# Attention: the reciprocals of the last step's sums and their wide copy, moved between the two masked sums of a step

## The chip, the cores and the metric

One core of a Trainium2 chip runs the whole kernel. The metric is the device time of one execution in microseconds; the kernel before took 997.19 us (median of three runs). Engines are named as in the profile: PE is TensorE (PEld its weight loads), DVE is VectorE, ACT is ScalarE, POOL is GpSimd, SP issues DMAs.

## The reference, cut to what matters

Two residual layers on 1024 tokens of width 1024. The even layer runs, side by side, a sparse softmax attention of 8 heads (head width 64, the 256 best keys of each query by an indexer) and a gated linear attention (GLA). The odd layer is a gated recurrence. The change lies in the softmax attention:

```python
logits = jnp.einsum('bthd,btkhd->bthk', qb, k_sel).astype(jnp.float32) * dh ** -0.5
logits = logits + jnp.moveaxis(bias, -1, -2)
logits = jnp.where(valid[:, :, None, :], logits, -jnp.inf)
p = jax.nn.softmax(logits, axis=-1).astype(v.dtype)
return jnp.einsum('bthk,btkhd->bthd', p, v_sel)
...
a_out = a_out.reshape(b, s, A_WIDTH) * jax.nn.silu(ag)
...
mix = jnp.concatenate([a_out, g_out], axis=-1) @ even_w_out[e]
```

The kernel doesn't gather the chosen keys. It adds a mask (0 for a chosen key, a large negative number for the others) to full rows of logits, exponentiates them, and divides the product with the values by the sum of the exponentials afterwards.

## The kernel before, in words

Each engine has its own hand-written list of instructions, and semaphores tie the lists together; no scheduler or planner moves anything. An engine that waits holds up everything behind it in its list.

Attention is done in 32 steps (`NW`), numbered n: head pair p = n // 8, query block qb = n % 8 of 128 tokens. A step handles two heads, e = 0 and 1, over w = (qb + 1) * 128 keys. The lists run in a loop over a, in which a part belongs to step a, a part to step a-1 and a part to step a-2:

- TensorE, step a: `head_logits(a)` for both heads (L1867 to L1869; it waits until both masked sums of step a-1 are done), then for each group of up to four key blocks of step a-1 `turn` (transposes of the exponentials, L2010) and behind each group one quarter of a projection of a later head pair (`pair_part`, L1755 to L1757), then `spread_inverse(a-1)` (L2018: the transpose of `rl`, which is what brings the inverse sums of step a-1 into the layout of the result), then `weigh(a-1)` (L2026, the products with the values), then the projection quarters that are left. The table of projection quarters per step is 4, 4, 2, 2, 2, 2, 0, 0 for each of the first three groups of eight steps and 4, 4 in steps 24 and 25; so 14 steps (6, 7, 14, 15, 22, 23 and 26 to 33) have none. In steps 28 to 31 two transposes of the GLA result (`turn_gla`, L2039) are in this list too: one in front of `spread_inverse`, one behind `weigh`.
- VectorE, step a: the scaling of projections that have ended (L1505, L1511), `attended(a-2)` (L1545 or L1547, and L1548: result times inverse), `inverses(a-1)` (L1535, a reciprocal of the two sums of each row, and L1536, a copy that spreads them to a tile `rl` of 128 x 128), `masked(a, 0)`, `masked(a, 1)`. A masked sum adds mask and bias to the logits in PSUM, writes them to `prob` and finds the row's maximum (L1523, two instructions); L1529 negates the maximum. In steps 28 to 31 `gate_b`, a product of a transposed GLA piece with its gate (L1560), stands between the two masked sums, and another one behind `attended`.
- ScalarE, step a: copies of the transposes of step a-1 to SBUF (L1116), then the exponentials of step a (L1104), which also give the sums that `inverses` reads.
- GpSimd, step a: `near_bias(a, 1)` (L795: the near keys' position bias for head 1 is added into the mask in place, once head 0's masked sum has read it), `near_bias(a+1, 0)`, then in some steps a weight tile's low part (L679; L670 for the output weights in steps 26 to 33) and, in steps 4 to 7, the rescaling of the GLA output (L783), which is loaded and stored by SP between two pieces.

So one step's masked sum of head 1 waits for GpSimd, which waits for head 0's masked sum. `inverses(n)` waits for both exponentials of step n, and `spread_inverse(n)` waits for `inverses(n)`. The core of the wait on TensorE:

```python
def spread_inverse(n):
    pe.wait_ge(rl_ready, n + 1)
    if n:
        pe.wait_ge(out_done, n)
    pe.transpose(ps[:, 7, P:2 * P], rl[:, n % 2, :, :], ident[:, :]).then_inc(rl_full, 1)
```

Of the kernel before, what the change touches and what calls it, by code (L numbers as in the profile page):

```python
# [56 lines left out]
def pieces(w):  # L57

    return (1, w) if w <= HALF else (2, w // 2)
# [26 lines left out]
def build(nc, x, x_cols, pre_cols, index_w, rel_bias, pre_norm, post_norm, even_w_in, even_gate_w2, gate_b2, even_w_out,  # L86
# [66 lines left out]
    def mask_of(qb):  # L153
        return score_of(qb) if qb in QBS else low_mask[:, qb * P:(2 * qb + 1) * P]
# [278 lines left out]
    NW = PAIRS * NT  # L433
# [16 lines left out]
    def buffer_of(n, e):  # L450

        return 2 * e + n % 2

    def column_of(n, e):

        return n % 2 * 2 + e
# [3 lines left out]
    def pieces_at(a):  # L460

        return (2 * (a - 28), 2 * (a - 28) + 1) if 28 <= a < 28 + len(B_PIECES) // 2 else (None, None)
# [827 lines left out]
    def _(dve):  # L1290
        steps = Tally(dve_step)

        def own(ins):

            steps(ins)
            dve.wait_ge(dve_step, steps.n)
# [203 lines left out]
        def scale_pair_result(p, f):  # L1500
            hf, j = divmod(f, 2)
            dve.wait_ge(proj_full, nth_product("pair", p, f) + 1)
            if 4 * p + f >= 2:
                dve.wait_ge(proj_free, low_count("pair", p, f) - 2)
            dve.tensor_tensor(scaled[:, f % 2, :], ps[:, PAIR_BANK(p, f), :], inv_rms[:, hf * HALF:(hf + 1) * HALF], ALU.mult).then_inc(pair_scaled, 1)  # L1505

        def low_pair_result(p, f):
            hf, j = divmod(f, 2)
            cols = slice(hf * HALF, (hf + 1) * HALF)
            dve.wait_ge(proj_high, len(FIRST) + 4 * p + f + 1)  # L1510
            dve.scalar_tensor_tensor(qkL[p % 2][:, j, cols], scaled[:, f % 2, :], LOGIT_SCALE[j], qkH[p % 2][:, j, cols].bitcast(F32),  # L1511
                                     ALU.mult, ALU.subtract).then_inc(proj_free, 1)

        def masked(n, e):
            i, c, qb = buffer_of(n, e), column_of(n, e), n % NT
            w = (qb + 1) * P
            banks, wb = pieces(w)
            b = S_BANK[e]
            dve.wait_ge(s_full[e], n + 1)
            dve.wait_ge(near_ready, 2 * n + e + 1)  # L1520
            if n >= 2:
                dve.wait_ge(turn_full, 2 * blocks_of[n - 2][-1] + e + 1)
            dve.tensor_tensor_reduce(out=prob[:, i, 0:w].rearrange("p (b w) -> p b w", b=banks),  # L1523
                                     in0=ps[:, b:b + banks, 0:wb],
                                     in1=mask_of(qb).rearrange("p (b w) -> p b w", b=banks),
                                     scale=1.0, scalar=NEG, op0=ALU.add, op1=ALU.max,
                                     accum_out=mx[:, c:c + 1]).then_inc(s_masked[e], 1)
            dve.wait_ge(s_masked[e], n + 1)
            dve.tensor_scalar(nmx[:, c:c + 1], mx[:, c:c + 1], -1.0, None, ALU.mult).then_inc(max_ready[e], 1)  # L1529

        def inverses(n):
            c = column_of(n, 0)
            for e in range(2):
                dve.wait_ge(exp_done[e], n + 1)
            own(dve.reciprocal(inv, lsum[:, c:c + 2]))  # L1535
            dve.tensor_copy(rl[:, n % 2, :, :], inv.unsqueeze(2).to_broadcast([P, 2, A_DIM])).then_inc(rl_ready, 1)  # L1536

        def attended(n):
            p, qb = divmod(n, NT)
            dve.wait_ge(rl_full, n + 1)  # L1540
            dve.wait_ge(pv_done, 2 * (blocks_of[n][-1] + 1))
            toks = slice(qb * P, (qb + 1) * P)
            if p:
                dve.wait_ge(a_gate_in[qb // 4], 16 * p)
                own(dve.tensor_tensor(rl_wide[:, :], ps[:, 7, P:2 * P], a_gate[:, toks], ALU.mult))  # L1545
            else:
                own(dve.tensor_copy(rl_wide[:, :], ps[:, 7, P:2 * P]))  # L1547
            dve.tensor_tensor(mixT[:, p, toks], ps[:, 7, 0:P], rl_wide[:, :], ALU.mult).then_inc(out_done, 1)  # L1548

        def gate_first_pair():  # L1550
            dve.wait_ge(a_gate_0_in, 16)
            dve.wait_ge(out_done, NT)
            dve.tensor_tensor(mixT[:, 0, :], mixT[:, 0, :], a_gate_0[:, :], ALU.mult).then_inc(a_gated, 1)

        def gate_b(i):
            j, hf = B_PIECES[i]
            cols = slice(hf * HALF, (hf + 1) * HALF)
            dve.wait_ge(b_gate_in[j], 16)
            dve.wait_ge(b_turned, i + 1)
            dve.tensor_tensor(mixT[:, KD // 2 + j, cols], ps[:, 0, :], mixT[:, KD // 2 + j, cols], ALU.mult).then_inc(b_gated, 1)  # L1560
# [23 lines left out]
        for a in range(NW + 3):  # L1584
            for p, f in ended:
                if ended[p, f] == a - 1:
                    scale_pair_result(p, f)
            if a == 0:
                for hf in range(2):
                    dve.wait_ge(gate_out[hf], 16 * KD)  # L1590
            if a == 2 * NT + 2:
                dve.wait_ge(a_gated, 1)
            if 0 <= a - 2 < NW:
                attended(a - 2)
            if pieces_at(a - 1)[1] is not None:
                gate_b(pieces_at(a - 1)[1])
            for p, f in ended:
                if ended[p, f] == a - 1:
                    low_pair_result(p, f)
            if 0 <= a - 1 < NW:  # L1600
                inverses(a - 1)
            if a < NW:
                masked(a, 0)
                if pieces_at(a)[0] is not None:
                    gate_b(pieces_at(a)[0])
                masked(a, 1)
            if a == 0:
                dve.wait_ge(gla_root, 1)
                dve.reciprocal(grstd, grms).then_inc(gla_norm, 1)
            if a == NT + 4:  # L1610
                gate_first_pair()
# [621 lines left out]
```

## Time and profile before

| What | Value |
|---|---|
| Times of three runs | 993.92, 997.19, 1001.05 us |
| The profiled execution, its own time | 996.41 us |
| Its span | 994.2 us |
| PE busy | 958.2 us, 96% of the span |
| DVE busy | 638.2 us, 64% |
| ACT busy | 531.1 us, 53% |
| POOL busy | 343.0 us, 35% |

The span runs from the first to the last instruction, and the execution's own time is a little longer. The attention steps lie between about 365 and 583 us of the span. TensorE's clock has two levels, 1.2 and 2.4 GHz; the column PEclk gives the granted part of the higher one as a mean over a stretch. A timeline row gives start, duration, engine, line, operation and tile, and in brackets how long the engine sat idle before it and what ended that.

### The profile page before, as it was taken

What the parts mean: (1) busy time and instruction counts of PE and PEld (TensorE: products, weight loads), DVE (VectorE), ACT (ScalarE), POOL (GpSimd) and SP (SyncE); (2) the same over time, 40 slices, a digit from 0 to 9 for tenths busy, and PEclk for the clock granted to TensorE, in tenths of its full rate; (3) what the DMA queues carried; (4) which work ended last, traced back from release to release, by engine and by line L of the source; (5) the groups of instructions that cost most, each with busy time, mean ns of one, the idle gap of its engine ahead of it and who ended that gap; (6) DMA issues with size and microseconds to landing.
All of it is one profiled execution on the core that took longest, in us unless ns stands there. A gap on an engine that the chain in (4) does not pass through costs nothing.

```text
span 994.2 us, 15059 instructions
## 1 busy us (share of the span) xinstructions
PE 958.2 (96%) x5650; PEld 782.8 (79%) x5650; DVE 638.2 (64%) x1100; ACT 531.1 (53%) x909; POOL 343.0 (35%) x437
## 2 busy tenths in 40 slices
PE   7999999999998999899999989999999999999997
PEld 5888899888776777677776768888888888888885
DVE  5349899599698935446364725673659393989252
ACT  6647688867664344546454744434364462785211
POOL 0022364466777525442322651111422221225100
PEclk9999999999999999999999899999999999999999
DMA  9515321011332342331011552221311121113062
GB/s 351 159 44 79 59 56 43 2 29 46 97 96 64 97 127 66 128 84 34 33 53 59 208 180 96 84 85 64 97 52 43 43 64 42 43 43 128 1 212 84
DMA packets 69982, 83.88 MB, mean 84 GB/s; under 512 B 3432, under 2 KB 52632, under 8 KB 69912
## 3 DMA queue, kind: packets, MB, share of 16 engines
q1 hardware_dynamic: 68496, 81.33, 25.4%
q10 hardware_dynamic: 1416, 1.63, 1.4%
q8 instruction: 43, 0.70, 0.3%
q14 instruction: 27, 0.22, 0.1%
HBM read 64.07 MB, written 18.35 MB: 83 GB/s over the span
## 4 chain that ended last, share of the span: by engine, by line
PE 58%; DVE 5%; ACT 2%; issue 2%; DMA 1%; POOL 1%; DVEq 0%; ACTq 0%; POOLq 0%
PE ps L1755 16%; PE ps L1757 16%; PE ps L1756 16%; PE ps L2010 3%; PE ps L2026 3%; PE ps L1867 1%; DMA g_two<-gla_d 1%; PE ps L1868 1%; PE ps L1869 1%; ACT pT L1116 1%; POOL g_two L783 1%; DMA gla_d<-g_two 1%; DVE prob L1523 1%; PE ps L2090 1%; DVE tmp L1624 1%
## 5 line engine op out<-in xcount | busy, mean ns | idle before, releaser
L1755 PE MATMUL ps<-hH,wH 128*128 128x512 f32 (+1 forms) x356 | 141.6, 398 | 0.9 <-DVE scaled L1505 0.9
L1756 PE MATMUL ps<-hL,wH 128*128 128x512 f32 (+1 forms) x356 | 136.0, 382 | 0.0
L1757 PE MATMUL ps<-hH,wL 128*128 128x512 f32 (+1 forms) x356 | 136.0, 382 | 0.0
L1755 PE MATMUL ps<-h1H,w_slot_H 128*128 128x512 f32 x256 | 99.8, 390 | 0.0
L1757 PE MATMUL ps<-h1H,w_slot_L 128*128 128x512 f32 x256 | 99.6, 389 | 0.0
L1756 PE MATMUL ps<-h1L,w_slot_H 128*128 128x512 f32 x256 | 99.6, 389 | 0.0
L1368 DVE TENSOR_SCALAR_CACHE_REDUCE junk<-score,cand 128x768 bf16<-128x768 f32 (+3 forms) x128 | 96.7, 810 | 1.1
L679 POOL TENSOR_TENSOR wL<-raw,wH 128x1024 fp32r<-128x1024 f32 x28 | 70.2, 2515 | 56.9 <-ACT wH L871 56.4
L676 POOL TENSOR_TENSOR w_slot_L<-raw,w_slot_H 128x1024 fp32r<-128x1024 f32 x16 | 41.3, 2582 | 125.1 <-ACT w_slot_H L867 125.1
L1755 PEld LDWEIGHTS ps<-hH,wH 128*128 128x128 f32 x356 | 67.3, 189 | 16.8 <-issue 5.2
L1755 PE MATMUL ps<-wH,hH 128*128 128x256 f32 x256 | 75.2, 294 | 3.0 <-ACT bv L955 2.3
L1757 PEld LDWEIGHTS ps<-hH,wL 128*128 128x128 f32 x356 | 67.2, 189 | 13.4
L1756 PEld LDWEIGHTS ps<-hL,wH 128*128 128x128 f32 x356 | 67.4, 189 | 10.9
L972 ACT ACTIVATE signs<-score,cand 128x1024 bf16<-128x1024 f32 x64 | 69.9, 1092 | 6.8 <-POOL cand L701 3.9
L1756 PE MATMUL ps<-wL,hH 128*128 128x256 f32 x256 | 72.3, 283 | 0.0
L1757 PE MATMUL ps<-wH,hL 128*128 128x256 f32 x256 | 72.3, 282 | 0.0
L1104 ACT ACTIVATE prob<-prob,small 128x128 f32<-128x128 f32 (+7 forms) x64 | 49.5, 775 | 40.2 <-DVE small L1529 40.2
L1523 DVE CUSTOM_DVE_ANT_0 prob<-ps,score 128x384 f32<-128x384 f32 (+5 forms) x48 | 42.7, 890 | 27.1 <-POOL score L795 22.6
L1116 ACT ACTIVATE pT<-ps 128x512 f32<-128x512 f32 (+3 forms) x96 | 43.1, 487 | 28.8 <-PE ps L2010 27.2
L1755 PEld LDWEIGHTS ps<-wH,hH 128*128 128x128 f32 x256 | 48.9, 191 | 11.1 <-issue 11.1
L1757 PEld LDWEIGHTS ps<-h1H,w_slot_L 128*128 128x128 f32 x256 | 48.0, 188 | 10.1
L1755 PEld LDWEIGHTS ps<-h1H,w_slot_H 128*128 128x128 f32 x256 | 48.0, 188 | 9.9 <-issue 0.2
(287 smaller groups left out, 2354.6 us busy)
## 6 DMA issues: line engine op xcount, KB each, us to landing
raw<-in_even_w_in SPq DMA_DIRECT2D x28, 512.0 KB, 4.1
raw<-in_odd_w_in SPq DMA_DIRECT2D x16, 512.0 KB, 4.0
xt<-in_x_cols SPq DMA_DIRECT2D x8, 512.0 KB, 8.8
xn<-in_x SPq DMA_DIRECT2D x8, 512.0 KB, 9.9
gate_d<-gst SPq DMA_DIRECT2D x16, 256.0 KB, 2.2
raw_row<-in_even_w_out SPq DMA_DIRECT2D x8, 512.0 KB, 3.6
xt<-in_x SPq DMA_DIRECT2D x8, 512.0 KB, 3.4
x_d<-xt SPq DMA_DIRECT2D x8, 512.0 KB, 2.6
```

Of the source, the lines that this page charges most:

```text
L676: pool.tensor_tensor(w_slot_L[s][:, :, :], raw[:, c % 2, :, :], w_slot_H[s][:, :, :].bitcast(F32), ALU.subtract).then_inc(w_lo, 1)
L679: pool.tensor_tensor(wL[:, s, :, :], raw[:, c % 2, :, :], wH[:, s, :, :].bitcast(F32), ALU.subtract).then_inc(w_lo, 1)
L972: act.activation(signs[:, 0:(qb + 1) * P], score_of(qb), ACT.Sign, bias=cand[:, col].bitcast(F32), scale=-1.0, accum_out=cnt[:, col]).then ...
L1104: act.activation(prob[:, i, 0:w], prob[:, i, 0:w], ACT.Exp, bias=nmx[:, c:c + 1], accum_out=lsum[:, c:c + 1]).then_inc(exp_done[e], 1)
L1116: act.activation(pT[group_in_step(g)][:, e, 0:m * P], ps[:, TURN_BANK[e], 0:m * P], ACT.Copy).then_inc(turn_out, 1)
L1368: return steps(dve.tensor_scalar(junk1[:, j % 2, 0:(qb + 1) * P], score_of(qb), threshold, None, op, ALU.add, accum_out=dst[:, j:j + 1]))
L1523: dve.tensor_tensor_reduce(out=prob[:, i, 0:w].rearrange("p (b w) -> p b w", b=banks), in0=ps[:, b:b + banks, 0:wb], in1=mask_of(qb).rearr ...
L1755: pe.matmul(dst, lH, rH, start=k == 0, stop=False)
L1756: pe.matmul(dst, lH, rL, start=False, stop=False)
L1757: return pe.matmul(dst, lL, rH, start=False, stop=k == nk - 1)
L2010: last = pe.transpose(ps[:, TURN_BANK[e], i * P:(i + 1) * P], prob[:, buffer_of(n, e), (first + i) * P:(first + i + 1) * P], ident[:, :])
L2026: both = [pe.matmul(ps[e * A_DIM:(e + 1) * A_DIM, 7, 0:P], v[:, kb, (2 * p + e) * A_DIM:(2 * p + e + 1) * A_DIM], pT[group_in_step(g)][:, ...
```

## The change

`inverses(a - 1)` is taken from in front of `masked(a, 0)` and put in front of `masked(a, 1)`. What is computed is the same.

```diff
-            if 0 <= a - 1 < NW:
-                inverses(a - 1)
             if a < NW:
                 masked(a, 0)
                 if pieces_at(a)[0] is not None:
                     gate_b(pieces_at(a)[0])
+            if 0 <= a - 1 < NW:
+                inverses(a - 1)
+            if a < NW:
                 masked(a, 1)
```

Only VectorE's list changes. In its list, step 1 (L1511 is the low half of a projection result, `low_mask` the mask of the first query blocks, ISA the two instructions of a masked sum, - before and + after):

```order
 L1511 SCALAR_TENSOR_TENSOR qkL_122<-scaled,qkH_120 128x512
-L1535 RECIPROCAL small<-small 128x2
-L1536 COPY rl<-small 128x128
 L1523 ISA prob,small<-ps,low_mask 128x256
 L1523 ISA small 128x1
 L1529 TENSOR_SCALAR small<-small 128x1
+L1535 RECIPROCAL small<-small 128x2
+L1536 COPY rl<-small 128x128
 L1523 ISA prob,small<-ps,low_mask 128x256
```

The reciprocal and the copy of step 0 have moved behind head 0's masked sum of step 1.

On VectorE again, step 28, where a GLA piece is multiplied by its gate (L1560) between the two masked sums (L1545 and L1548 are `attended`, `score` holds the mask):

```order
 L1545 TENSOR_TENSOR rl_wide<-ps,a_gate 128x128
 L1548 TENSOR_TENSOR mixT<-ps,rl_wide 128x128
-L1535 RECIPROCAL small<-small 128x2
-L1536 COPY rl<-small 128x128
 L1523 ISA prob,small<-ps,score 128x640
 L1523 ISA small 128x1
 L1529 TENSOR_SCALAR small<-small 128x1
 L1560 TENSOR_TENSOR mixT<-ps,mixT 128x512
+L1535 RECIPROCAL small<-small 128x2
+L1536 COPY rl<-small 128x128
 L1523 ISA prob,small<-ps,score 128x640
```

The pair has moved behind head 0's masked sum and behind the gate product; steps 29 to 31 have the same order.

## Rows read from the trace of the kernel before

**Rows 1.** The page's chain that ended last, by engine

```profile
PE 58%; DVE 5%; ACT 2%; issue 2%; DMA 1%; POOL 1%; DVEq 0%; ACTq 0%; POOLq 0%
```

**Rows 2.** Waits, 364 to 580 us: us in total, times, longest

```profile
PE ps L1867 <- DVE small L1523: 3.8, 3, 2.7
...
PEld ps L2018 <- DVE rl L1536: 3.7, 7, 1.4
```

**Rows 3.** Line 1536, the wide copy: ns min/median/max

```profile
L1536 DVE COPY rl<-small x32: 226/227/1116, 373.9 to 576.9; 128x128 f32<-128x128 f32 x32
```

**Rows 4.** Timeline, step 1: start us, us, engine, line, operation

```profile
373.75 0.16 DVE L1535 RECIPROCAL small<-small 128x2 f32<-128x2 f32 x1
...
373.94 0.23 DVE L1536 COPY rl<-small 128x128 f32<-128x128 f32 x1
374.08 0.42 DVE L1523 CUSTOM_DVE_ANT_0 prob<-ps,low_mask 128x256 f32<-128x256 f32 x1
...
374.22 0.33 PE L2018 MATMUL ps<-ident,rl 128*128 128x128 f32 x1
...
374.54 0.15 DVE L1529 TENSOR_SCALAR small<-small 128x1 f32<-128x1 f32 x1
374.65 0.67 POOL L795 TENSOR_TENSOR low_mask<-nearm,near 128x256 f32<-128x256 bf16 x1 [4.16 <-DVE small L1523]
```

**Rows 5.** Timeline, two copies of `rl` asked for while POOL works

```profile
395.90 1.04 POOL L783 TENSOR_TENSOR g_two<-g_two,small 128x512 f32<-128x512 f32 x1
...
396.26 0.76 DVE L1536 COPY rl<-small 128x128 f32<-128x128 f32 x1
...
545.35 2.37 POOL L670 TENSOR_TENSOR woL<-raw_row,woH 128x1024 fp32r<-128x1024 f32 x1
...
546.69 1.12 DVE L1536 COPY rl<-small 128x128 f32<-128x128 f32 x1
```

**Rows 6.** Timeline, steps 2, 10 and 12: `rl` on PE, and negations of head 0

```profile
381.75 0.32 PE L2018 MATMUL ps<-ident,rl 128*128 128x128 f32 x1
...
382.20 0.15 DVE L1529 TENSOR_SCALAR small<-small 128x1 f32<-128x1 f32 x1
...
439.09 0.27 PE L2018 MATMUL ps<-ident,rl 128*128 128x128 f32 x1
...
439.27 0.15 DVE L1529 TENSOR_SCALAR small<-small 128x1 f32<-128x1 f32 x1
...
450.38 0.15 DVE L1529 TENSOR_SCALAR small<-small 128x1 f32<-128x1 f32 x1
...
450.47 0.28 PE L2018 MATMUL ps<-ident,rl 128*128 128x128 f32 x1
```

**Rows 7.** Timeline, steps 28 and 31

```profile
554.87 0.27 PE L2018 MATMUL ps<-ident,rl 128*128 128x128 f32 x1
555.03 2.38 POOL L670 TENSOR_TENSOR woL<-raw_row,woH 128x1024 fp32r<-128x1024 f32 x1
...
555.14 0.69 DVE L1560 TENSOR_TENSOR mixT<-ps,mixT 128x512 f32<-128x512 f32 x1 [1.33 <-PE ps L2039]
...
572.54 2.39 POOL L670 TENSOR_TENSOR woL<-raw_row,woH 128x1024 fp32r<-128x1024 f32 x1
...
573.96 1.22 DVE L1523 CUSTOM_DVE_ANT_0 prob<-ps,score 128x1024 f32<-128x1024 f32 x1
```

**Rows 8.** Windows: us, then busy of PE, PEld, DVE, ACT, POOL, PEclk, DMA, GB/s

```profile
414.00:416.00 2.00, 0.00 (x0) 0.00 (x0) 0.73 (x1) 0.00 (x0) 1.53 (x3) 1.00 0.29 109
416.00:418.00 2.00, 1.21 (x10) 0.86 (x10) 1.17 (x5) 1.27 (x3) 0.00 (x0) 0.97 0.41 154
418.00:420.00 2.00, 1.97 (x7) 1.78 (x8) 0.77 (x5) 1.10 (x2) 0.00 (x0) 0.50 0.75 245
420.00:422.00 2.00, 2.00 (x10) 1.60 (x10) 0.00 (x0) 0.00 (x0) 1.10 (x2) 0.68 0.06 22
576.00:578.00 2.00, 0.71 (x5) 0.42 (x4) 0.93 (x3) 2.00 (x5) 0.33 (x1) 1.00 0.73 246
```

## The prediction

> **What bounds the kernel now.** I read the page's chain first: TensorE holds 58% of it and VectorE 5% [rows 1]. The edit touches only the attention part (about 365 to 583 us), so I read the waits of that stretch next. TensorE waited for VectorE's masked sums 3 times, 3.8 us in all, the longest of these 2.7 us, and its weight queue waited 7 times, 3.7 us, for `rl`, the wide copy [rows 2]. So TensorE, working through its own list, sets the pace of most steps; the masked sums pace it rarely, and the wide copy already comes late in some steps. Then I read single steps of the timeline.
>
> What decides is which of two results of VectorE is late on TensorE. In step a TensorE runs, in order: logits of step a, transposes of step a-1 with a projection part behind each, the transpose of `rl` of step a-1 (L2018), the value products, the other projection parts. Before, `rl` is made in front of both masked sums. After, it is made behind the first.
>
> **The reader's unit: step 1** [rows 4]. VectorE starts the reciprocal at 373.75, the copy at 373.94 (0.19 later), the first masked sum at 374.08. So the pair holds the first masked sum back by 374.08 - 373.75 = 0.33 us: that is the whole gain of the move per step. TensorE's row for `rl` starts at 374.22, 0.05 behind the copy's end (373.94 + 0.23 = 374.17), after a wait: the projection parts around it are back to back, so each microsecond by which `rl` is later is added to TensorE's work.
>
> After the change the first masked sum starts at 373.75 and its negation (L1529), at 374.54 before, at 374.54 - 0.33 = 374.21. Something else starts there too: GpSimd's bias addition for the second head, which waits for the first masked sum, starts 0.11 after that negation (374.65 - 374.54). So in the new order GpSimd starts at 374.32, and the reciprocal at the same moment; the copy is asked for at 374.51, 0.19 us into a GpSimd instruction of 0.67 us.
>
> **What a copy costs beside GpSimd.** Of 32 copies the shortest took 226 ns, the median 227, the longest 1116 [rows 3]. The long ones are those asked for while GpSimd was working. The one at 396.26 ended at 397.02, GpSimd's instruction at 395.90 + 1.04 = 396.94; the one at 546.69 ended at 547.81, GpSimd's at 545.35 + 2.37 = 547.72 [rows 5]. Both end 0.08 to 0.09 behind GpSimd's end, however long that was: the copy stands still until GpSimd's instruction is over. I found four such copies, and 28 of 0.23 us at times when GpSimd was idle.
>
> The shortest lead of GpSimd over a copy in these rows is 0.36 us (396.26 - 395.90), in the new place it is 0.19; so I bound the new copy from both sides: 0.23 us, not held, or until GpSimd's end. I take the second, since GpSimd is the first to start, as in both rows. The Trainium skill (SBUF — State Buffer, section "Who interferes with whom") says that a VectorE copy in a two-port mode and a GpSimd instruction lock each other out of a shared pair of ports, and that whoever issues first keeps it for the whole instruction. No row shows a lead of 0.19 us; by that rule every copy in the new place is held, and by the other end none is: the two sums are the forecast and the first rival.
>
> **Steps with projection work.** New `rl` row on TensorE = old negation - 0.33 + 0.11 + 0.67 + 0.09 (copy's end) + 0.05 = old negation + 0.59.
> - Step 1: 374.54 + 0.59 = 375.13 against 374.22: 0.91 later. Steps 9, 17 and 25 repeat it: 4 x 0.91 = 3.6.
> - Step 2: 382.20 + 0.59 = 382.79 against 381.75: 1.04; step 18 repeats it: 2.1. Step 10: 439.27 + 0.59 against 439.09: 0.8 [rows 6].
> - Step 12: 450.38 + 0.59 = 450.97 against 450.47: 0.5, and step 20 repeats it: 1.0. In step 4 the same is covered by the 2.7 us for which TensorE waits at step 8's logits, where GpSimd's rescaling of the GLA result (a load and store chain) is late.
> - Elsewhere (3, 5 to 8, 11, 13 to 16, 19, 21 to 24) I cost it at nothing: there transposes of two groups, or the exponentials' wait, come before `rl` on TensorE. Where that cover is a shade too short it costs 0.1 in four steps of wide rows.
> - That GLA chain starts behind step 4's bias addition, 0.33 earlier: -0.3, once.
>
> Sum: 3.6 + 2.1 + 0.8 + 1.0 - 0.3 = 7.2 us.
>
> **Steps 28 to 31.** Here the diff puts the pair behind one more thing: the first gate product of the GLA output (L1560), which waits for a TensorE transpose. In step 28 that product starts at 555.14 and ends at 555.83; the reciprocal can start at 555.74 (in rows 4 VectorE's next instruction starts 0.09 before the copy's end) and the copy is asked for at 555.93. GpSimd is then in the split of an output weight tile, 555.03 to 557.41 [rows 7]. The copy ends at 557.50 and TensorE's `rl` row starts at 557.55, against 554.87: 2.7 us. In steps 29 and 30 the same rows stand in the same distances, with 2.6 each. The second masked sum, behind the copy, is late too, but the value products and the next logits, which wait for TensorE, take longer, so it adds nothing. In step 31 no logits follow, and what is late next is the second masked sum, whose exponential the last transposes wait for: the copy ends at 572.54 + 2.39 + 0.09 = 575.02, the sum starts 0.09 before, at 574.93, against 573.96: 1.0 later. Nothing new waits in SP's queue; the ACT and GpSimd lists keep their order and only shift. Step 26 (`rl` 1.0 later, masked sum 0.3 earlier, both waited for) gives about 0. Sum: 2.7 + 2.6 + 2.6 + 1.0 = 8.9 us.
>
> **TensorE's clock.** After a TensorE stretch with nothing to do (414 to 416: busy 0.00) the granted clock fell to 0.50, that is 1.2 GHz for 2.4: by the means 0.97, 0.50 and 0.68 of the next three windows of 2 us for 2 x 2 x (0.03 + 0.50 + 0.32) = 3.4 us; in 576 to 578, with 0.71 us busy in short pieces, it stayed at 1.00 [rows 8]. The new gaps of steps 28 to 30 (2.6 us each) are near the first case: 3.4 us at half rate lose 1.7 us of work each, 5.1 in all. Bounds: 0, and 1.7 in each of the 7 steps with a gap of 0.8 to 1.0 us besides (11.9).
>
> **Sum.** 7.2 + 8.9 + 5.1 = 21.2 us. The profiled execution took 996.41 us (span 994.2), 0.8 below the median of the runs, 997.19: forecast 997.2 + 21.2 = 1018 us.
>
> **Rivals.**
> 1. The copy isn't held in its new place. Then it ends 0.34 earlier in the nine steps counted (0.11 + 0.19 + 0.23 behind the negation instead of 0.11 + 0.67 + 0.09): 7.2 - 3.1 = 4.1; in steps 28 to 30 `rl` is read at 555.93 + 0.23 + 0.05 = 556.21, 1.34 late, 4.0 in all; step 31 0.4. Together 8.5: 1006 us. For it: no lead as short as 0.19 in the trace; against: both rows 5, and in steps 28 to 30 the lead is 0.9.
> 2. The clock falls in the filled steps also: 7.2 + 8.9 + 5.1 + 11.9 = 33.1: 1030 us. For it: a gap of about 1 us beside thin transposes; against: 576 to 578 in rows 8.
> 3. Faster: the first masked sum is what paces the 14 steps without projection work, and `rl` is read so late that its delay is hidden. Then 14 x 0.33 = 4.6 us are gained: 993 us. It decides from the point at which TensorE stands waiting for masked sums in each of these steps. For it: 0.33 us does go from the sums' path, and GpSimd's bias and the exponentials start earlier; against: 3 such waits in the whole stretch, and 7 for `rl`.
>
> **How the numbers follow.** The forecast gets 0.72, rival 1 0.09, rival 2 0.13, rival 3 0.06. About 1% (10 us) is what a measurement of this kernel tells from no change. Slower by more than that: forecast, rival 2 and a little of rival 1, 0.86; within it: most of rivals 1 and 3, 0.13; faster: 0.01. The range runs from just below rival 1 to rival 2's centre, 1005 to 1030, which leaves out rival 3 and half of rival 2, about 0.13.
>
> **What would show it.** Right: `rl` copies of 0.5 to 0.6 us in most steps and about 1.5 in steps 28 to 30; waits of TensorE's weight queue for `rl` grown from 3.7 us [rows 2] to 15 or more; granted clock 0.50 after 557. Wrong: copies at 0.23 us (rival 1); no new waits at L2018, with fewer waits for the sums (rival 3); TensorE at 0.50 in the first three periods of eight steps (rival 2).

## The result, and the profile after

| | Median, us | Lowest to highest | Runs |
|---|---|---|---|
| Before | 996.04 | 993.92 to 1001.05 | 4 |
| Changed | 1019.38 | 1015.78 to 1021.71 | 4 |

The changed kernel takes 1.0215 times as long, with a 95% interval of 1.0181 to 1.025. Run once more beside other kernels, it took 1018.69 us against 998.09, a ratio of 1.0217 (1.0187 to 1.0246). The forecast was 1018.0 us in a range of 1005 to 1030. The profiled execution took 1021.71 us, the longest of the four, with a span of 1019.6.

The chain that ended last, by engine, in the changed kernel, to be read beside [rows 1]:

```profile
PE 55%; DVE 7%; ACT 2%; issue 2%; DMA 1%; POOL 1%; DVEq 0%; POOLq 0%; ACTq 0%
```

TensorE gave up 3 points and VectorE took 2. The waits of the attention stretch, 364 to 606 us, say for what (us in total, times, longest). From line 1602 on the numbers are one higher than before: L2019 was L2018 (the transpose of `rl`), L2027 was L2026 (the value products), L1868 was L1867.

```profile
PEld ps L2019 <- DVE rl L1536: 25.4, 17, 3.5
...
PE ps L2019 <- DVE rl L1536: 19.5, 16, 3.3
...
PE ps L1868 <- DVE small L1523: 2.3, 1, 2.3
```

TensorE's own wait for `rl` before was this:

```profile
PE ps L2018 <- DVE rl L1536: 1.2, 1, 1.2
```

Before, the weight queue waited 3.7 us for `rl` [rows 2]; now 25.4, 17 times. TensorE itself waited 1.2 us and now 19.5; the two rows aren't to be added, since the weight load and its product wait for the same tile. TensorE's wait for masked sums fell only from 3.8 to 2.3 us. So the masked sums were made earlier and TensorE had little use for it, while it stood still for what was made later.

The group of the wide copy (ns: shortest, median, longest), to be read beside [rows 3]:

```profile
L1536 DVE COPY rl<-small x32: 226/586/2330, 379.4 to 602.3; 128x128 f32<-128x128 f32 x32
```

The median went from 227 to 586 ns. Of the 32 copies, 29 now began while a GpSimd instruction ran, and each of these ended 0.08 to 0.09 us behind that instruction's end; before it was four. Why is seen in step 1, the unit of the prediction [rows 4], in the timeline of the changed kernel (start us, us, engine, line, operation):

```profile
379.14 0.15 DVE L1529 TENSOR_SCALAR small<-small 128x1 f32<-128x1 f32 x1
...
379.25 0.67 POOL L795 TENSOR_TENSOR low_mask<-nearm,near 128x256 f32<-128x256 bf16 x1 [3.83 <-DVE small L1523]
...
379.42 0.59 DVE L1536 COPY rl<-small 128x128 f32<-128x128 f32 x1
...
380.06 0.33 PE L2019 MATMUL ps<-ident,rl 128*128 128x128 f32 x1 [0.93 <-DVE rl L1536]
...
437.70 0.15 DVE L1529 TENSOR_SCALAR small<-small 128x1 f32<-128x1 f32 x1
...
437.98 0.23 DVE L1536 COPY rl<-small 128x128 f32<-128x128 f32 x1
438.09 0.67 POOL L795 TENSOR_TENSOR low_mask<-nearm,near 128x256 f32<-128x256 bf16 x1 [7.46 <-DVE small L1523]
...
438.26 0.33 PE L2019 MATMUL ps<-ident,rl 128*128 128x128 f32 x1 [0.55 <-DVE rl L1536]
...
565.48 2.34 POOL L670 TENSOR_TENSOR woL<-raw_row,woH 128x1024 fp32r<-128x1024 f32 x1
565.57 2.33 DVE L1536 COPY rl<-small 128x128 f32<-128x128 f32 x1
...
567.96 0.47 PE L2019 MATMUL ps<-ident,rl 128*128 128x128 f32 x1 [3.29 <-DVE rl L1536]
...
568.36 1.98 PE L2027 MATMUL ps<-pT,v 128*64 128x128 f32 x16
```

Step 1 is the first group of rows. GpSimd's bias addition starts at 379.25 and ends at 379.92; the copy, asked for at 379.42, ends at 380.01, 0.09 later, and TensorE reads it at 380.06, after 0.93 us of standing still. From the negation to the `rl` row it is 0.92 us, just the 0.11 + 0.67 + 0.09 + 0.05 of the prediction's sum.

The rows at 437 are step 9. There GpSimd began 0.39 us behind the negation and not 0.11, so the copy was first. What kept it isn't shown, but it isn't the change: in the kernel before, step 9's addition began 0.39 us behind its negation too (431.63 to 432.02). The copy took 0.23 us, and TensorE waited 0.55. The same work, with a copy that isn't held: this is the prediction's first rival in a single step, and it is worth 0.38 us of wait.

The rows from 565 are step 28. GpSimd's split of a weight tile started 0.09 us before the copy was asked for, and the copy lasted 2.33 us, to 0.08 behind the split's end. TensorE waited 3.29 us, and then worked at half clock: 16 value products in 1.98 us. The windows (PE, PEld, DVE, ACT, POOL busy, PEclk, DMA, GB/s) show this fall, to be read beside [rows 8]:

```profile
564.00:566.00 2.00, 0.67 (x7) 0.43 (x4) 1.42 (x6) 2.00 (x4) 1.78 (x3) 1.00 0.56 147
566.00:568.00 2.00, 0.04 (x1) 0.04 (x1) 2.00 (x2) 0.36 (x2) 1.82 (x1) 0.70 0.87 289
568.00:570.00 2.00, 2.00 (x17) 1.71 (x17) 0.80 (x3) 1.13 (x3) 0.00 (x0) 0.50 1.03 403
570.00:572.00 2.00, 2.00 (x12) 1.40 (x10) 1.09 (x3) 0.74 (x1) 0.00 (x0) 0.50 0.82 336
572.00:574.00 2.00, 2.00 (x16) 1.56 (x13) 0.55 (x2) 0.00 (x0) 0.00 (x0) 0.59 0.02 6
```

**Where the time went.** I call the time from the first logits row of step 0 to the first output product the attention stretch, and split it in three: idle (the stretch less TensorE's busy time), lost to the clock (in each window of 2 us, TensorE's busy time times 1 less PEclk, summed), and the rest, TensorE's busy time as it would be at full clock. All in us:

| Kernel | Stretch | Idle | Lost to the clock | Rest |
|---|---|---|---|---|
| Before | 216.45 | 13.2 | 6.3 | 197.0 |
| Before, second profile | 217.05 | 13.8 | 6.3 | 197.0 |
| Changed | 235.92 | 28.1 | 9.0 | 198.9 |
| Changed, second profile | 234.86 | 27.9 | 7.9 | 199.1 |
| E1, changed, copy from PSUM | 223.35 | 22.5 | 1.5 | 199.4 |
| E2, moved in steps 1 to 27 alone | 222.19 | 20.7 | 3.0 | 198.6 |
| E3, moved in steps 28 to 31 alone | 225.47 | 20.9 | 6.4 | 198.2 |
| E4, pair ahead of the gate product | 222.18 | 20.6 | 2.9 | 198.7 |
| E5, pair at the step's beginning | 213.03 | 12.1 | 4.6 | 196.3 |
| E5, second profile | 213.10 | 12.2 | 4.7 | 196.2 |
| E6, order of before, copy from PSUM | 218.54 | 14.3 | 7.4 | 196.9 |
| E7, E5 and copy from PSUM | 213.41 | 12.7 | 4.6 | 196.1 |

By the means of two profiles each, the change adds 18.6 us to the stretch: 14.5 idle, 2.2 clock, 2.0 rest. Half of the rest is about 0.2 us more in each of the steps 2, 4, 12, 18 and 20, in which TensorE began to wait for `rl`; why its busy time grows there isn't shown. Behind the stretch it adds 1.1 (from the first output product to the end of the span, 409.64 and 409.63 us before, 410.64 and 410.85 after), since the first output products ran at half clock for longer; E2, E3 and E4 have this too and the others not, and what decides it isn't shown. Together 19.7, where the medians of the two comparisons differ by 23.3 and 20.6; the interval of the ratio is 3 to 3.5 us to either side. The start of the stretch isn't the change's: it stood at 368.11 and 371.42 in the two profiles of before, at 373.04 and 368.09 in the two of the changed kernel.

### The profile page after: what moved, and what is told of

Same layout as the page of the kernel before. It is cut to its first block, busy times and chain, and to the rows that moved or that the text cites. A ratio compares the mean times of both kernels' runs of the same rounds, so it can differ in the third digit from the quotient of the medians.

```text
span 1019.6 us, 15059 instructions
## 1 busy us (share of the span) xinstructions
PE 968.0 (95%) x5650; PEld 789.1 (77%) x5650; DVE 649.8 (64%) x1100; ACT 530.8 (52%) x909; POOL 343.3 (34%) x437
## 4 chain that ended last, share of the span: by engine, by line
PE 55%; DVE 7%; ACT 2%; issue 2%; DMA 1%; POOL 1%; DVEq 0%; POOLq 0%; ACTq 0%
PE ps L1756 15%; PE ps L1757 15%; PE ps L1758 15%; PE ps L2027 3%; PE ps L2011 2%; DVE rl L1536 1%; PE ps L1868 1%; DVE scaled L1505 1%; DVE prob L1523 1%; ACT qkH L1098 1%; PE ps L2019 1%; DMA g_two<-gla_d 1%; PE ps L1870 1%; PE ps L1869 1%; DMA gla_d<-g_two 1%
## 5 line engine op out<-in xcount | busy, mean ns | idle before, releaser
L1758 PEld LDWEIGHTS ps<-hH,wL 128*128 128x128 f32 x356 | 67.1, 189 | 13.2
L795 POOL TENSOR_TENSOR score<-nearm,near 128x256 f32<-128x256 bf16 x48 | 31.8, 676 | 83.3 <-DVE small L1523 82.8
L1756 PEld LDWEIGHTS ps<-wH,hH 128*128 128x128 f32 x256 | 50.1, 196 | 12.1 <-issue 12.1
```

Source lines behind the costliest of these rows:

```text
L795: pool.tensor_tensor(dst, nearm[:, qb, NEAR - w:NEAR], near[:, p % 2 * 2 + e, NEAR - w:NEAR], ALU.add).then_inc(near_ready, 1)
L1756: pe.matmul(dst, lH, rH, start=k == 0, stop=False)
L1758: return pe.matmul(dst, lL, rH, start=False, stop=k == nk - 1)
```

## The experiments

The theory was that of the prediction: TensorE stands still for the wide copy, which is late because it stands behind a masked sum (and in steps 28 to 31 behind a gate product too) and because GpSimd's instruction holds it to its end. The main rivals: it is the place alone and holding costs nothing; it is the clock alone; it is the place between the two sums, even without the gate product. E1 to E4 ran on one chip, where the kernel before took 999.71 us in the median of 17 runs; E5 to E7 and the changed kernel once more on another. The transpose of `rl` is L2020 in E1, L2021 in E2 and E3, L2019 in E4 and L2018 in E5; the wide copy is L1537 where it reads PSUM.

**E1: the changed order, with a copy that GpSimd can't hold.** The reciprocals are written to a free corner of a PSUM bank and the wide copy reads them there. Against the changed kernel:

```diff
-            own(dve.reciprocal(inv, lsum[:, c:c + 2]))
-            dve.tensor_copy(rl[:, n % 2, :, :], inv.unsqueeze(2)...
+            inv_ps = ps[:, 7, 2 * P:2 * P + 2]
+            own(dve.reciprocal(inv_ps, lsum[:, c:c + 2]))
+            dve.tensor_copy(rl[:, n % 2, :, :], inv_ps.unsqueeze(2)...
```

> The changed order, with the inverse sums kept in PSUM, so that the wide copy reads PSUM as L1547 does (0.29 us there). Attention stretch = first logits of step 0 to first output product; 216.5 us before, 235.9 after the change. Theory (a later rl on TensorE, made later still because GpSimd's running instruction holds the copy): no copy over 0.35 us; nine filled steps lose about 0.28 us less each (6.9 to 4.4 us), steps 28 to 30 about 1.4 us each instead of 3 to 4, step 31 0.4: stretch 225.5 us (223 to 230), total about 10 us below the changed kernel. Rival A (only the place in VectorE's list counts, the holding does not matter): stretch stays at 234 to 236 us. Rival B (most of the loss is TensorE's lower clock after gaps): the gaps of steps 28 to 30 halve and no fall to 0.50 is left there, stretch under 223 us.

Measured: 1007.69 us, ratio to before 1.0094 (1.0056 to 1.0132), stretch 223.35. The group of the copy, and steps 1 and 28 in E1's timeline:

```profile
L1537 DVE COPY rl<-ps x32: 290/291/293, 375.5 to 585.5; 128x128 f32<-128x128 f32 x32
```

```profile
375.36 0.67 POOL L795 TENSOR_TENSOR low_mask<-nearm,near 128x256 f32<-128x256 bf16 x1 [3.83 <-DVE small L1523]
...
375.54 0.29 DVE L1537 COPY rl<-ps 128x128 f32<-128x128 f32 x1
...
375.88 0.33 PE L2020 MATMUL ps<-ident,rl 128*128 128x128 f32 x1 [0.65 <-DVE rl L1537]
...
558.91 0.33 PE L2020 MATMUL ps<-ident,rl 128*128 128x128 f32 x1 [1.26 <-DVE rl L1537]
```

The copy of step 1 (375.54 to 375.83) runs wholly inside GpSimd's addition (375.36 to 376.03), and all 32 copies take 290 to 293 ns. The wait of step 1 falls from 0.93 to 0.65 us, and that of steps 28 to 31 from 3.29, 2.35, 2.39 and 1.80 to 1.26 each. So holding is shown. It isn't the whole: against before, E1 still has 9.0 us more idle time (22.5 less 13.5), which is the place, but for the 0.06 us by which each copy from PSUM is longer. Against the changed kernel it has 5.5 less idle and 7.0 less lost to the clock: no wait of E1 in steps 28 to 31 brought a fall. Its profile also lacks the fall that before has in steps 26 and 27, which flatters it: this execution took 1004.14 us, the lowest of its five.

**E2 and E3: the change in two halves.** E2 moves the pair in steps 1 to 27 alone, E3 in steps 28 to 31 alone. E2 against the changed kernel (E3 has `a < 28` in these places):

```diff
+            if a >= 28 and 0 <= a - 1 < NW:
+                inverses(a - 1)
             if a < NW:
                 masked(a, 0)
...
-            if 0 <= a - 1 < NW:
+            if not (a >= 28) and 0 <= a - 1 < NW:
                 inverses(a - 1)
```

> The pair is moved in steps 1 to 27 and stands as before from step 28 on. Theory: only the filled steps' loss is left: stretch 216.5 + 6.9 = 223.4 us, total about 7 us above before, waits for rl 0.9, 0.9 and 0.35 us in steps 1, 2, 4 of each eight. Rival C (a later rl is covered by slack further on, and the whole loss stems from steps 28 to 31): stretch 216 to 218 us.

> The pair is moved in steps 28 to 31 alone. Theory: the end's loss alone: stretch 216.5 + 12.6 = 229.1 us, total about 13 us above before, copies of 1.4 us or more in steps 28 to 30. Rival C: 235 us. Rival D (the two parts need each other, as the early steps shift GpSimd's list): under 223 us.

Measured: E2 1004.13 us, ratio 1.0046 (1.0021 to 1.0071); E3 1009.6 us, ratio 1.0109 (1.0071 to 1.0147). The waits for `rl` in E2, and the `rl` rows of steps 28 and 29 in E3 (the next two wait 2.38 and 1.79):

```profile
PEld ps L2021 <- DVE rl L1536: 14.8, 14, 2.5
```

```profile
555.82 0.33 PE L2021 MATMUL ps<-ident,rl 128*128 128x128 f32 x1 [1.19 <-DVE rl L1536]
...
564.91 0.33 PE L2021 MATMUL ps<-ident,rl 128*128 128x128 f32 x1 [2.36 <-DVE rl L1536]
```

Against the means of before, E2 adds 7.2 us idle and E3 7.4: 14.6, where the whole change adds 14.5. The idle times of the two halves add up, though not in each step: in step 28, at the seam, E2 has 0.8 us more than before and E3 1.2 less than the changed kernel. The stretches don't add up: 5.4 + 8.7 = 14.1 against 18.6. The difference is in the clock: it loses 3.3 less than before in E2 and as much as before in E3, but 2.2 more in the changed kernel. In E3 step 28's wait is 1.19 us and brings no fall; in the changed kernel it is 3.29 and does. Step 28 of E3 is also a second place where the copy came first: it began at 555.54 and took 0.23 us, ahead of the split, which waited for ScalarE until 556.14. Its wait of 1.19 us is close to E1's 1.26: that is the place without the holding. E2 came out under its expected number by the clock, E3 mostly by step 28.

**E4: the pair behind the first masked sum, but ahead of the gate product in steps 28 to 31.** Against the changed kernel:

```diff
                 masked(a, 0)
-                if pieces_at(a)[0] is not None:
-                    gate_b(pieces_at(a)[0])
             if 0 <= a - 1 < NW:
                 inverses(a - 1)
             if a < NW:
+                if pieces_at(a)[0] is not None:
+                    gate_b(pieces_at(a)[0])
                 masked(a, 1)
```

> The pair behind the first masked sum in all steps, but in steps 28 to 31 in front of the gate product L1560 instead of behind it. Theory: in those steps the copy is asked for beside the 0.67 us bias addition and not beside the 2.4 us weight split, so it takes 0.6 us and rl is there before TensorE wants it: stretch 223.5 us as with the move in steps 1 to 27 alone, no gap over 0.5 us at rl in steps 28 to 31. Rival E (standing behind the masked sum is what costs at the end, not the gate product and the split): 230 us or more.

Measured: 1006.57 us, ratio 1.0068 (1.0046 to 1.0091). Step 28 in its timeline:

```profile
563.78 1.30 POOL L795 TENSOR_TENSOR score<-nearm,near 128x256 f32<-128x256 bf16 x2 [0.39 <-DVE small L1523]
563.95 0.58 DVE L1536 COPY rl<-small 128x128 f32<-128x128 f32 x1
...
564.46 0.68 DVE L1560 TENSOR_TENSOR mixT<-ps,mixT 128x512 f32<-128x512 f32 x1
...
564.59 0.33 PE L2019 MATMUL ps<-ident,rl 128*128 128x128 f32 x1 [0.36 <-DVE rl L1536]
```

Here the copy is held too, but by a bias addition, and TensorE waits 0.36 us where the changed kernel makes it wait 3.29. The stretch, 222.18, is E2's 222.19. In steps 29 to 31 TensorE doesn't wait for `rl` at all. So in steps 28 to 31 the place between the sums costs next to nothing. What costs there is the place behind the gate product, where the reciprocal starts late and the next GpSimd instruction is a split of 2.35 us.

**E5: the pair moved the other way,** to the beginning of VectorE's step, ahead of the low half of the projection result. Against the kernel before:

```diff
+            if 0 <= a - 1 < NW:
+                inverses(a - 1)
             for p, f in ended:
                 if ended[p, f] == a - 1:
                     low_pair_result(p, f)
-            if 0 <= a - 1 < NW:
-                inverses(a - 1)
             if a < NW:
                 masked(a, 0)
```

> The pair is moved the other way: ahead of the scaled second half of a projection part (the product with LOGIT_SCALE), so that VectorE's list in a step begins with the reciprocal and the copy, and the rest keeps the order of before. The masked sums keep their place behind both. Theory (TensorE's list sets the pace and the wide copy is what it waits for): the waits of TensorE and its weight queue for rl, 3.7 us and 1.2 us in the kernel before, mostly go; the stretch from the first logits to the first output product, 216.45 us before, is 2 to 3.5 us shorter, 213 to 214.5. Rival F (the place of the pair ahead of the sums matters only by the sums): the sums aren't earlier, so no change, 216 to 217. Rival G (the exponentials end too late for an earlier reciprocal): the reciprocal waits for ScalarE in its new place and holds up the scaled product and with it the projection's next part: the stretch is longer than 217.

Measured: 994.18 us in the median of 12 runs against 998.09 in 29 of before: ratio 0.9956 (0.9938 to 0.9974). It is a little faster than the kernel before, by 0.4%, and so than both. Its waits for `rl`, and step 1 in its timeline:

```profile
PEld ps L2018 <- DVE rl L1536: 0.6, 1, 0.6
PE ps L2018 <- DVE rl L1536: 0.3, 1, 0.3
```

```profile
377.34 0.23 DVE L1536 COPY rl<-small 128x128 f32<-128x128 f32 x1
...
377.93 0.69 DVE L1511 SCALAR_TENSOR_TENSOR qkL<-scaled,qkH 128x512 fp32r<-128x512 f32 x1 [0.37 <-ACT qkH L1098]
...
378.83 0.27 PE L2018 MATMUL ps<-ident,rl 128*128 128x128 f32 x1
...
420.32 0.38 PE L1867 MATMUL ps<-qkH 64*128 64x256 f32 x2 [1.19 <-DVE small L1523]
```

The pair now stands in a gap in which VectorE waited for ScalarE, and still leaves 0.37 us of it, so it delays nothing in this step. The waits of the weight queue go from 3.7 us to 0.6. But of the 3.7 us of the stretch (mean 216.75 to 213.07), 1.6 are clock. Step 8's wait for a masked sum was 2.7 us in the kernel before [rows 2], with a fall of the clock behind it [rows 8], and is 1.19 here (the row at 420.32) without one. So I ran it and the kernel before again.

> The kernel with the pair ahead of the scaled second half once more. Its first profile had a stretch of 213.03 us, 3.4 under the kernel before, but only some 1.1 of it in the steps where rl was waited for; 2.1 to 2.4 came at step 8, where the granted clock didn't fall. Theory (step 8's fall comes or not in any of these orders): either again 212.5 to 213.5, or with the fall 214.5 to 215.5; the steps 1, 2, 9, 10, 17, 18, 25 gain 0.05 to 0.2 each in both cases. Rival K (the earlier pair itself prevents the fall): no fall at 414 to 426 again.

> The kernel before once more, for the spread of its profile. The question is whether the clock's loss in its attention stretch (in windows of 2 us, TensorE's busy time times 1 less the granted clock: 6.6 us in the first profile, 1.7 of it behind step 8's wait, 4.6 from 544 to 556) belongs to the program or to the execution. Theory (it belongs to the program's gaps, with some chance at step 8, where TensorE waits 2 to 3 us): the fall around step 26 and 27 comes again with 4 to 5 us lost; step 8's comes or not; stretch 214.5 to 217 us. Rival J (where the clock falls is chance throughout): the fall of steps 26 and 27 is gone or under 2 us, and the stretch 212 to 214.

Measured: E5 again had a stretch of 213.10 and no fall from 410 to 430 us; the kernel before again had 217.05 with a fall there and one in steps 26 and 27. So the difference repeats. That the earlier pair prevents the fall is not shown: E3, whose order is that of before up to step 27, had no fall there either, after a wait of 1.81 us, nor had the second profile of the changed kernel, after 2.33 us. What E5 gains without the clock is 2.1 us.

**E6 and E7: the copy from PSUM, with the pair in its old place and in E5's.** The diffs are E1's, on the kernel before and on E5.

> The order of before; the reciprocals are written to PSUM, and the wide copy reads them there, so that GpSimd doesn't hold it. Theory (held copies are worth their time only where TensorE waits for them): in the kernel before only 4 of 32 copies were held, by 0.53, 0.89 and less, each beside projection work or weights' splits; all 32 copies should take 0.29 us, 0.06 more than a copy that isn't held; that costs TensorE 0.06 in each of some 8 steps where it waits for rl (0.5 us) and gives back up to 1.4: the stretch is 215.5 to 217. Rival H (holding is not what PSUM changed in the kernel with the new order; that kernel was 12 us better because a copy from PSUM leaves GpSimd undisturbed): then GpSimd's bias additions and rescalings get faster here too, and the stretch is 3 us or more shorter, under 213.5.

> The pair ahead of the scaled second half, and the copy from PSUM: both edits of the two runs above in one kernel. Theory: the waits for rl go and no copy is held; stretch 212.5 to 214.5 us, that is 2 to 4 us under the kernel before, ratio 0.996 to 0.998. If the two gains don't add up (the copy is not held at its earlier place anyway), it equals the kernel with the earlier pair alone within 0.5 us in the stretch.

Measured: E6 997.83 us, ratio 0.9998 (0.9978 to 1.0019); E7 996.28 us, ratio 0.998 (0.9962 to 0.9998). In the old place nothing is to be gained from a copy that can't be held: only four are held there, and TensorE's products didn't wait for `rl` in these four steps. E6's stretch, 218.54, lies above the 215.5 to 217 expected: against the means of before it has 1.1 more of clock and 0.8 more of idle time, in one profile, of the longest of its 12 executions. That a copy from PSUM helps by leaving GpSimd undisturbed is out: then E6 would have been some 3 us faster. E7, with a stretch of 213.41, is no better than E5.

**The changed kernel again.**

> The changed kernel once more, on the chip of the three others. Theory (the time of the filled steps comes from the program alone, that of the end partly from the clock): offsets of the logits' starts against the kernel before within 0.3 us of the first profile's up to step 27 (step 2 by 0.9, step 3 by 1.9, step 8 by 1.8), apart from steps where a DMA comes late; copies in steps 28 to 30 of 2.3, 1.4, 1.4 us; the falls of the granted clock in steps 28 to 31 may stand one step further on or back, so the stretch may differ by 1.7 us for each fall that comes or goes: 232 to 238 us. Rival I (the end's falls are chance): a stretch under 231 us.

Measured: stretch 234.86; copies of 2.34, 1.38 and 1.43 us in steps 28 to 30, as in the first profile. The starts of the logits met the first profile's up to step 8. From step 9 on they stood 1.2 us lower, since the fall of the clock at step 8 didn't come, and 1.65 at step 27, so the 0.3 us expected was missed. Now the clock fell behind each of the waits of steps 28 to 31. The first of the four falls, from the windows:

```profile
560.00:562.00 2.00, 0.54 (x3) 0.32 (x5) 2.00 (x2) 0.20 (x2) 1.32 (x1) 0.80 0.90 245
562.00:564.00 2.00, 2.00 (x17) 1.67 (x18) 0.33 (x4) 1.63 (x3) 0.00 (x0) 0.50 1.02 416
564.00:566.00 2.00, 2.00 (x17) 1.49 (x16) 1.25 (x3) 0.24 (x1) 0.00 (x0) 0.85 0.57 234
```

It cost 0.54 x 0.20 + 2 x 0.50 + 2 x 0.15 = 1.4 us; the other three, in the same way, 1.6, 1.6 and 1.7. In the first profile the falls behind the waits of steps 28, 30 and 31 cost 2.8, 1.5 and 1.6, and the one of step 29 brought none.

## Why the prediction came out

The forecast, 1018.0 us, was right, with its mechanism; one term of its sum was too large, and in part the terms met their numbers by luck. Point by point:

- **The reader's unit** was exact: 0.91 us forecast for step 1, and 0.91 measured (`rl` at 380.06 - 373.04 behind the stretch's start, against 374.22 - 368.11 before).
- **Held to GpSimd's end** was the choice between two bounds, and it was the right one. The leads in the new place were shorter than any before, 0.17 us in step 1 and 0.09 in step 28, and the copies were held. The Trainium skill (SBUF — State Buffer, section "Who interferes with whom") has it that whoever issues first keeps the shared pair of ports for the whole instruction; these two rows agree. In step 9 the copy was first and wasn't held; that GpSimd was held by it in turn isn't seen, as its addition took 0.67 us there as in step 1. The Trainium skill (VectorE: DVE Perf Modes, section "Mode 2×_2P — use both read ports for one tensor") has it that the two-port mode works from SBUF alone, since PSUM has one read port for VectorE. E1's 32 copies of one length agree, and the longer time, 290 ns against 226, fits it.
- **The filled steps** were put at 7.2 us. By the starts of the logits, each counted from its own stretch's start, the changed kernel was 7.1 us late at step 27 (12.0 by the spans' times, less the 4.9 by which its stretch began later), with 0.35 given back by the copy of step 9 that was not held. The prediction had counted step 9 as a repeat of step 1, which it was not in the kernel before either. That the sum was met is partly luck: in the second profile the changed kernel was 5.5 late at step 27, as the clock didn't fall behind step 8's wait. At step 28, in the first profile, it was 6.3 late, since the fall of the clock in steps 26 and 27 was shorter. Steps 4, 12 and 20 cost 0.55 each, and step 4's part was given back at step 8, as said.
- **Steps 28 to 31.** The waits of 3.29, 2.35 and 2.39 us stand for the forecast 2.7, 2.6 and 2.6. Step 28's is longer because the split started only 0.09 us before the copy was asked for, and not 0.90 before it; so the copy waited for nearly all of it. The prediction had taken the old distance between the split and the gate product over into the new order. The split started 1.37 us behind the first negation in both kernels. But the gate product waits for TensorE, and before, TensorE was in the half clock of steps 26 and 27 there: its transposes ahead of it took 1.91 us (552.68), against 1.09 in the changed kernel (563.14). So the gate product began 0.66 us behind that negation, and not 1.48.
- **Step 31** went another way than forecast. The second masked sum was 0.93 us later, counted from the logits of its step, where 1.0 was forecast, but the last transposes no longer waited for its exponential. TensorE stood still for `rl` instead, 1.80 us, and 1.2 of this came back at the last transposes, where the waits of before (0.64 and 0.77) shrank to 0.25 in all. Without the clock the step cost 0.6 us.
- **Without the clock** the forecast was 7.2 + 8.9 = 16.1 us; measured are 14.5 idle and 2.0 rest, 16.5. The waits were a little longer than forecast and the clock cost less: two errors that partly cancel in the total.
- **The clock** was the step that was mis-sized: 5.1 us forecast, 2.2 measured in the stretch and 1.2 more in the first 30 us behind it (1.7 lost there in both profiles of before, 2.8 and 3.0 after). The falls themselves came and cost 5.9 and 6.3 us in steps 28 to 31, so "3 x 1.7" was near. What was left out is that before had a fall of its own in steps 26 and 27, of 4.6 us in both of its profiles, which in the changed kernel cost 1.6 in both. A fall that is already paid for was not counted as something that can shrink. The order counts for this without deciding it: the pair in its old place or earlier lost 4.5 to 4.7 there in six profiles and 1.6 in E3, the pair between the sums 1.4 to 1.6 in four and nothing in E1.
- **The rivals.** The first (not held, 1006 us) was seen in step 9 and made in E1, 1007.69 us; but E1's waits in steps 28 to 31, 1.26 us where the rival had 1.34, are a better sign than its total, whose clock differs. The second (falls in the filled steps) is out: in the first profile of the changed kernel the granted clock was 0.99 or more in every window from 428 to 556 us, steps 9 to 25, and in the windows of steps 1 to 7. The third (faster by the earlier sums) is out: TensorE's waits for the sums fell by 1.5 us, its own waits for `rl` rose from 1.2 to 19.5.

What stays open is why the low clock of steps 26 and 27 lasts as long as it does. The windows of the kernel before, second profile:

```profile
548.00:550.00 2.00, 0.99 (x11) 0.72 (x9) 1.23 (x5) 1.19 (x3) 2.00 (x3) 0.64 0.97 338
550.00:552.00 2.00, 2.00 (x11) 1.35 (x8) 1.69 (x4) 1.22 (x4) 1.53 (x1) 0.50 0.94 365
552.00:554.00 2.00, 1.63 (x12) 1.23 (x12) 1.18 (x6) 1.61 (x4) 1.63 (x3) 0.50 0.78 270
```

and of E3, which has the same order up to there and the same wait of 1.21 us in step 26:

```profile
546.00:548.00 2.00, 0.99 (x14) 0.72 (x10) 1.23 (x5) 1.19 (x3) 2.00 (x3) 1.00 0.95 351
548.00:550.00 2.00, 2.00 (x11) 1.32 (x7) 1.69 (x4) 1.75 (x5) 1.55 (x1) 0.59 0.98 383
550.00:552.00 2.00, 1.67 (x13) 1.15 (x13) 1.17 (x6) 1.20 (x3) 1.62 (x3) 0.56 0.76 236
552.00:554.00 2.00, 1.97 (x20) 1.81 (x21) 1.47 (x5) 0.82 (x2) 2.00 (x1) 1.00 0.81 307
```

The first three rows of each are the same work. In E3 the clock falls one window later and is back two windows on; in the kernel before it stays at 0.50 until 558. Order and gaps alone don't decide it, so the 3 us that the change got back there may not come back in every execution.

## What to carry to other kernels

When two small producers on one engine change places, ask which of the two results the bounding engine stands still for, by the waits and by the row behind each, and not which of them is on the longer chain: here 0.33 us taken from the masked sums took 1.5 us from the waits, and the late copies added 18. Before putting an instruction behind a result that releases GpSimd, look whether it is of a kind that GpSimd can hold; if it is, the price is what is left of GpSimd's instruction, however small its own time. A fall of the clock is to be counted on both sides: those that new gaps bring and those that the trace already has.

## What had not been expected of the hardware

- A lead of 0.09 us was enough for GpSimd to hold a copy of 0.23 us for 2.33.
- The same copy with a PSUM source cost 0.06 us more (291 against 227 ns) and was never held, in 32 of 32 copies in each of three kernels.
- Falls of the clock are not a fixed price per gap. Behind waits of 2.35 us the clock fell in the second profile of the changed kernel and not in the first (step 29); behind step 8's wait of 2.3 us the first fell and the second didn't.
